# Lower tap diagonals on ACT, and LayerNorm's sums and rows at other places in TensorE's order

### What is the reference?

```python
def mixer(xn, w_in, conv_a_w, conv_b_w, conv_b_bias, ln_b_gain, ln_b_bias, w_out):
    h = jnp.einsum("btd,de->bte", xn, w_in)
    b_gate, c_gate, h_a, glu_val, glu_gate = jnp.split(
        h, [W_A, 2 * W_A, 3 * W_A, 3 * W_A + W_B], axis=-1)      # W_A = W_B = 512
    y_a = b_gate * causal_depthwise_conv(c_gate * h_a, conv_a_w)  # 3 taps
    g = glu_val * jax.nn.sigmoid(glu_gate)
    z = causal_depthwise_conv(g, conv_b_w) + conv_b_bias.astype(g.dtype)  # 31 taps
    y_b = jax.nn.silu(layer_norm(z, ln_b_gain, ln_b_bias))
    y = jnp.concatenate([y_a, y_b], axis=-1)
    return jnp.einsum("bte,ed->btd", y, w_out)
...
x = h + rms_norm(mix); x = x + rms_norm(swiglu(rms_norm(x)))    # then the second block: two layers
```

### Which lines change?

The lower diagonals of the third and fourth tap group are written by ACT, one at a time right after the high one, and no longer by DVE in one instruction. LayerNorm's sum for the mean goes behind tile 18, and DVE takes the mean ahead of tile 19's eviction. The mean's rows go behind output part 0, the sum of squares behind part 1 and the rows of the inverse deviation behind part 2, each one part earlier. DVE splits slots 23 and 25 later, ACT rounds slot 26 earlier, and GpSimd zeroes two buffers behind its second power.

```diff
-        DIAG_LO_STEP = {2: 0, 4: 1, 8: 2, 11: 3}
+        DIAG_LO_STEP = {2: 0, 4: 1}
...
 # TensorE, taps(i)
-                pe.wait_ge(g("diag_lo"), i + 1)
+                if i < 2:
+                    pe.wait_ge(g("diag_lo"), i + 1)
+                else:
+                    pe.wait_ge(g("diag_low"), TAPS_PE * (i - 1))
...
                 if j in TAP_STEP:
                     taps(TAP_STEP.index(j))
+                if j == 18:
+                    pe.wait_ge(g("z_done"), CT)
+                    ln_sums(0)
...
             out_part(0)
-            pe.wait_ge(g("z_done"), CT)
-            ln_sums(0)
-            out_part(1)
             pe.wait_ge(g("mean_done"), 1)
             ln_rows([st[:, 0, 3 + b:4 + b] for b in range(NB)])
-            out_part(2)
+            out_part(1)
             pe.wait_ge(g("zsq_done"), CT)
             pe.wait_ge(g("zc_done"), CT)
             ln_sums(1)
-            out_part(3)
+            out_part(2)
             pe.wait_ge(g("rstd_done"), 2)
             ln_rows([rstd[:, b:b + 1] for b in range(NB)])
+            out_part(3)
...
 # GpSimd
+            power(2)
             po.memset(vh[:, :, :, :].bitcast(F32), 0.0).then_inc(g("v_zero"), 1)
             po.memset(vl[:, :, :, :].bitcast(F32), 0.0).then_inc(g("v_zero"), 1)
-            power(2)
...
 # ACT, in the loop that writes the diagonals
                         act.activation(arh[:, d:d + P], ident, ACT.Copy, scale=cwr[:, c_:c_ + 1].bitcast(F32)).then_inc(g("diag_hi"), 1)
+                        if i >= 2:
+                            act.wait_ge(g("cw_split"), 1)
+                            act.activation(arl[:, d:d + P], ident, ACT.Copy, scale=cwl[:, c_:c_ + 1]).then_inc(g("diag_low"), 1)
...
             hi(24)
             hi(25)
+            hi(26)
             for i in range(CT):
                 act.wait_ge(g("lnt_done"), i + 1)
...
-            hi(26)
             hi(27)
...
 # DVE
+            mean = st[:, 0, 3:5]
...
+                if j == 19:
+                    v.wait_ge(g("ln_sum"), 1)
+                    v.tensor_scalar(mean, bank[7][:, 0:NB], 1.0 / WA, None, ALU.mult).then_inc(g("mean_done"), 1)
                 evacuate(j)
...
-            lo(23)
-            v.wait_ge(g("ln_sum"), 1)
-            v.tensor_scalar(mean, bank[7][:, 0:NB], 1.0 / WA, None, ALU.mult).then_inc(g("mean_done"), 1)
             v.wait_ge(g("ln_bcast"), 1)
             for i in range(CT):
                 v.tensor_tensor(zb[:, i, :], zb[:, i, :], bank[7][:, 0:T], ALU.subtract).then_inc(g("zc_done"), 1)
+            lo(23)
             lo(24)
-            lo(25)
             v.wait_ge(g("ln_sum"), 2)
             v.tensor_scalar(var[:, 0:NB], bank[7][:, 0:NB], 1.0 / WA, LN_EPS, ALU.mult, ALU.add).then_inc(g("var_done"), 1)
+            lo(25)
```

More of the change, by code:

```diff
@@ L624, in taps, with ln_sums, ln_rows @@
                 ins.then_inc(g("taps_done"), 1)
+            def ln_sums(p_):
+                for b in range(NB):
+                    for i in range(CT):
+                        src = zb if p_ == 0 else zsq
+                        ins = pe.matmul(bank[7][:, b:b + 1], src[:, i, b * P:(b + 1) * P], onec[:, 0:1],
+                                        start=i == 0 and b == 0, stop=i == CT - 1, skip_group_check=True)
+                ins.then_inc(g("ln_sum"), 1)
+            def ln_rows(factors):
+                for b in range(NB):
+                    ins = pe.matmul(bank[7][:, b * P:(b + 1) * P], factors[b].broadcast_to([P, P]), ident, start=b == 0,
+                                    stop=b == NB - 1, skip_group_check=True)
+                ins.then_inc(g("ln_bcast"), 1)
             kt_outer("in", xi, lambda k: pe.wait_ge(g("xt_lo"), k + 1), TM, 0,
@@ L1886, in _ @@
                 joined += 1
-            mean = st[:, 0, 3:5]
-            lo(23)
-            v.wait_ge(g("ln_sum"), 1)
-            v.tensor_scalar(mean, bank[7][:, 0:NB], 1.0 / WA, None, ALU.mult).then_inc(g("mean_done"), 1)
             v.wait_ge(g("ln_bcast"), 1)
```

### What does the profiler show before the change?

One profiled execution on the slowest core, in us unless ns is written; L12 is line 12 of the kernel. 1 busy time (PEld: TensorE's weight loads), 2 busy tenths in 40 slices (PEclk: granted clock), 3 DMA queues, 4 the chain that ended last, 5 costly groups with the idle time before them and its releaser, 6 DMA issues. The chain is left out here.

```text
span 985.4 us, 17828 instructions
## 1 busy us (share of the span) xinstructions
PE 937.8 (95%) x6188; PEld 849.8 (86%) x6188; DVE 722.9 (73%) x1425; ACT 545.7 (55%) x1077; POOL 58.5 (6%) x53
## 2 busy tenths in 40 slices
PE   6999889999999999879999999999799999999997
PEld 5999888888899999877888888889687888888886
DVE  4999566887866566576788887567888768888652
ACT  4771265656544455666556665444486656665442
POOL 1048300000000010000000000001000000000000
PEclk9999799999999999888999999999789999999998
DMA  9343353676566637401666666675320457666661
GB/s 236 112 114 103 107 149 91 199 211 187 171 192 177 187 113 209 118 1 40 174 191 193 190 191 178 177 193 168 93 87 1 133 153 210 187 192 189 186 181 43
DMA packets 275315, 148.49 MB, mean 151 GB/s; under 512 B 5961, under 2 KB 273210, under 8 KB 275258
## 3 DMA queue, kind: packets, MB, share of 16 engines
q1 hardware_dynamic: 274330, 146.02, 51.4%
q0 software_dynamic: 608, 1.52, 0.6%
q10 hardware_dynamic: 320, 0.20, 0.1%
HBM read 146.39 MB, written 1.06 MB: 150 GB/s over the span
## 5 line engine op out<-in xcount | busy, mean ns | idle before, releaser
L492 PE MATMUL bank<-x,whi 128*128 128x512 f32 x1184 | 408.5, 397 | 4.3 <-DVE wlo L1668 3.3
L491 PE MATMUL bank<-x,wlo 128*128 128x256 f32 x1036 | 289.6, 280 | 0.0
L1536 DVE TENSOR_TENSOR wlo<-raw,whi 128x1024 fp32r<-128x1024 f32 (+3 forms) x184 | 203.2, 1121 | 73.1 <-ACT whi L1117 72.9
L492 PEld LDWEIGHTS bank<-x,whi 128*128 128x128 f32 x1184 | 213.1, 188 | 47.1 <-DVE wlo L1668 4.2
L1117 ACT CAST whi<-raw 128x1024 fp32r<-128x1024 f32 (+3 forms) x184 | 175.0, 964 | 62.5 <-PE bank L477 39.2
L491 PEld LDWEIGHTS bank<-x,wlo 128*128 128x128 f32 x1036 | 195.3, 189 | 6.4
L1668 DVE TENSOR_TENSOR wlo<-raw,whi 128x1024 fp32r<-128x1024 f32 x108 | 131.9, 1221 | 20.9 <-ACT whi L1199 20.9
L475 PE MATMUL bank<-x,whi 128*128 128x256 f32 (+1 forms) x428 | 129.2, 302 | 14.2 <-DVE un L2128 5.4
L476 PE MATMUL bank<-x,whi 128*128 128x256 f32 (+1 forms) x428 | 126.0, 294 | 0.0
L477 PE MATMUL bank<-x,wlo 128*128 128x256 f32 (+1 forms) x428 | 125.8, 294 | 0.0
L492 PE MATMUL bank<-ar,whi 128*128 128x512 f32 x352 | 123.5, 398 | 0.0
(11 more groups left out here) (222 smaller groups left out, 1449.4 us busy)
## 6 DMA issues: line engine op xcount, KB each, us to landing
raw<-in_ffn_w_gate SPq DMA_DIRECT2D x44, 512.0 KB, 4.6
raw<-in_ffn_w_up SPq DMA_DIRECT2D x44, 512.0 KB, 4.6
raw<-in_ffn_w_down SPq DMA_DIRECT2D x32, 448.0 KB, 4.2
raw<-in_w_gate SPq DMA_DIRECT2D x22, 512.0 KB, 4.6
raw<-in_w_up SPq DMA_DIRECT2D x22, 512.0 KB, 4.3
raw<-in_w_in SPq DMA_DIRECT2D x20, 512.0 KB, 4.0
raw<-in_even_w_in SPq DMA_DIRECT2D x18, 512.0 KB, 4.6
raw<-in_ffn_w_down SPq DMA_DIRECT2D x16, 512.0 KB, 4.5
```

The source lines that it names most:

```text
L491: pe.matmul(o[:, 0:T], w[1], x[:, 0], start=False, stop=False, skip_group_check=True)
L492: ins = pe.matmul(o[:, 0:2 * T], w[0], x, start=first, stop=last, skip_group_check=True)
L1536: ins = v.tensor_tensor(l_, x, h_.bitcast(F32), ALU.subtract)
```

### What were the times without the change?

| | before |
|---|---|
| median of 3 runs | 983.83 us (983.08 to 986.28) |
| profiled execution | 987.18 us, span 985.4 us |
| TensorE (PE) busy | 937.8 us, 95% |
| DVE busy | 722.9 us, 73% |
| ACT busy | 545.7 us, 55% |
| GpSimd (POOL) busy | 58.5 us, 6% |
| mean granted TensorE clock | 0.971 of full speed |

### What did the forecast say?

The prediction took VectorE (DVE) to bound the kernel where the change acts; gaps 2.3, clock 4.9 and the wait 2.2 sum to 9.4 us, taken as 9, giving 975 us, range 971 to 980 us.

### Faster or slower?

Change in run time: -0.88%.

| | before | after |
|---|---|---|
| median | 983.47 us (983.08 to 986.28, 4 runs) | 975.83 us (974.11 to 976.91, 4 runs) |
| profiled execution | 987.18 us, span 985.4 us | 974.11 us, span 972.3 us |
| mean granted clock of it | 0.971 | 0.984 |

The ratio is 0.9912, with a 95% interval of 0.9889 to 0.9936: the kernel became faster by 7.6 us by the medians and by 8.7 us by the ratio, and the interval reaches from 6.3 to 10.9 us.

What follows compares the result with a forecast made beforehand.

Steps and rivals of the forecast that it cites:

- Of the 2.8 us of gaps at output part 0 about 2.3 us go: After the last input tile: sums behind tile 18 fill TensorE's queue while DVE catches up, removing about 2.3 of 2.8 us.
- Only about 2 us of DVE's relief reach the last tile: Input projection: DVE drops two diagonal products but meets TensorE at tiles 13 and 16; about 2 of nearly 5 us arrive.
- ACT's 30 more writes fit into its idle time: Tap groups three and four: 30 writes of 0.31 us, about 9 us, fit idle stretches; groups ready 5 and 7 us early.
- The 2.2 us wait ahead of output part 4 goes: LayerNorm: inverse deviation's rows precede the fourth output part, whose 24 products, about 2.9 us, cover scaling and SiLU; 2.2 us saved.
- 4.9 us come back from the clock: LayerNorm stage: without long gaps the clock stays at 2.4 GHz instead of 0.50, 0.50, 0.82 over 3, 5, 5 us.
- The forecast's way to the other side: ACT's longer blocks delay a weight split or taps by several us, the clock falls twice; 987 us; slower given 0.05.

### Why was the prediction right, and which terms were off?

The forecast was 975 us, 9 us below the median that it started from; 975.83 us was measured, 7.6 us less by the medians and 8.7 us by the ratio. Its mechanism was right: the kernel is faster because, between the input projection and the second half of the output projection, TensorE hardly waits for DVE any more, and because in the traced execution its clock no longer falls there.

The stage in which this happens runs from the start of the input projection's tile loop to the variance behind the output projection. In one trace of each kernel it takes 106.6 us instead of 116.8 us. About 5.6 us of that are waits and order at an unchanged clock: the kernel before needs 112.24 us for the stage when extra products keep TensorE busy in its gaps and the clock stays at 1.00. The rest, 4.6 us in that execution, is the clock.

| stage in one traced execution | us | granted clock in it |
|---|---|---|
| before, three executions | 116.82, 116.52, 115.14 | down to 0.50, 0.53 and 0.70 at 107 to 115 us |
| before, gaps filled with idle products | 112.24 | 1.00 |
| diagonals on ACT alone | 111.16 | 0.66 at 120 to 125 us |
| new order alone | 109.85 | 0.66 at 100 to 105 us |
| changed, deviation's rows put back | 109.28 | 1.00 |
| changed | 106.60 | 1.00 |

The clock falls behind the last of three gaps inside and ahead of output part 0 (0.58, 0.91 and 1.29 us, 2.8 us in all). In TensorE's timeline of the kernel before (start, duration, idle time in front) the products behind the second gap still take 0.28 us each, and those behind the third 0.42 us:

```profile
104.44 0.39 PE L475 MATMUL bank<-x,whi 128*128 128x256 f32 x1 [0.91 <-DVE x L1854]
...
105.13 0.28 PE L477 MATMUL bank<-x,wlo 128*128 128x256 f32 x1
106.70 0.58 PE L475 MATMUL bank<-x,whi 128*128 128x256 f32 x1 [1.29 <-DVE x L1854]
107.08 0.42 PE L476 MATMUL bank<-x,whi 128*128 128x256 f32 x1
```

Point by point:

- *Of the 2.8 us of gaps at output part 0 about 2.3 us go.* Right: one wait of 0.3 us is left. What follows went up by more, 2.9 us: the mean's sums, 1.7 us of TensorE time, now lie ahead of output part 0 where it would wait for DVE, and the last operand comes 1.2 us earlier.
- *Only about 2 us of DVE's relief reach the last tile, since DVE meets TensorE at tiles 13 and 16.* About right: DVE did wait there, 0.62 and 0.65 us, and 1.07 us at tile 19, behind the sums. With the diagonals alone on ACT the last operand came 2.4 us earlier. In the changed kernel it came 1.2 us earlier, for tile 19, now behind the sums, ends later, and with the new order alone it came 2.0 us later.
- *ACT's 30 more writes fit into its idle time.* Right: they follow each other at 0.29 us, the third group was ready 5.0 us before its taps, and TensorE waits for none of them.
- *The 2.2 us wait ahead of output part 4 goes.* Right: with the deviation's rows put back behind output part 3 the 2.2 us wait is back, the stage is 2.7 us longer, and the median is 977.88 us, 2.05 us above that of the changed kernel.
- *4.9 us come back from the clock.* The mechanism is shown in the stage; the size is the term that was mis-sized. It was read from a single execution, of 987.18 us, slower than every timed run (the slowest took 987.07 us), and taken off a median of 983.83 us. Up to output part 4, the stretch that the term covers, the lower clock cost 4.6 us in that execution, but 3.1 and 1.6 us in two more traces of the same kernel. In these two a second fall, behind the 2.2 us wait, cost another 1.2 and 1.3 us, which the forecast had at nothing. The three traces average 3.9 us for the whole stage.

With 3.9 us for the clock and 5.6 us for the rest the stage would give 9.5 us, and the interval of the measurement, 6.3 to 10.9 us, holds that as well as the 7.6 us of the medians, which leave only about 2 us for the clock (about 3 us by the ratio).

The timed runs explain part of the difference. Of those with a mean granted clock of at least 0.982, the kernel before took 980.5 to 981.4 us (11 of 28 runs) and the changed one 974.1 to 976.0 us (3 of 4), 5.5 us apart by their medians, close to the 5.6 us of waits and order. An estimate from the traces: apart from the stage and the second block's attention the two later traces of the kernel before take 739.6 and 739.9 us, so a run of 981 us, whose span is 1.8 us shorter, with the shorter attention of 126 us has some 113 to 114 us left for the stage, and the lower clock cost it 1 to 2 us. No such run was traced.

So the near hit is in part luck: waits and order gave 5.6 us where the forecast had 2.3 + 2.2 = 4.5 us, and the clock gave less than its 4.9 us. The total also holds what the change leaves alone. The clock falls in the second block's attention as well, and there one execution takes 126 us and another 130 us, in the kernel before as in some of its variants; with four runs of the changed kernel such differences do not average out. The kernel before with its gaps filled warns of the same: its stage was 4.6 us shorter, its median, 982.54 us, was not clear of that of the kernel before.

Each half of the change is worth something alone. The diagonals alone gave 3.4 us (ratio 0.9965, 0.9944 to 0.9986), the new order alone 5.9 us (0.9940, 0.9915 to 0.9965), together 9.3 us, against 8.7 us for the whole by the same measure; the intervals are too wide to say whether they add up. In the stage, where the three traces of before average 116.2 us, they save 5.0 and 6.3 us in one trace each and the whole 9.6 us, less than their sum. Both shrink the same gaps, and each alone leaves a gap, behind which the clock fell (2.17 us ahead of output part 4, 1.5 us ahead of the sums).

The forecast's way to the other side, ACT's longer blocks delaying a weight split or the taps, did not come: from 20 to 175 us the trace of the changed kernel lists waits of TensorE on DVE alone, of 0.2 to 1.1 us, and up to the end of the output projection only the 0.3 us for the last mixer operand.

### What carries over to other kernels?

Where one engine lags behind TensorE at the end of a stage, look for TensorE work that is ready by then (here 1.7 us of sums) and queue it ahead of the wait; and put a product that starts a long chain on other engines one block earlier, so that the next block covers the chain. Read the granted clock behind every group of short waits, as they can cost more than their own length: 2.8 us of gaps cost 1.6 to 4.6 us more here, and a single wait of 2.2 us behind them nothing, or 1.2 to 1.3 us more. Idle products in the gaps kept the clock up in the stage here, but the time of the kernel did not fall. But take the size of such a loss from several executions, and the value of a change from its medians, since the clock can fall elsewhere in the same run.

### What did the runs show of the hardware that I had not expected?

The clock's fall is not the same in every execution of one kernel. Behind the same three gaps (0.57 to 0.58, 0.90 to 0.91 and 1.29 us in all three traces) the windows from 107 to 115 us read 0.50 and 0.50, 0.64 and 0.53, or 0.70 and 0.84, and a wait of 2.2 us left the clock at 1.00 in one execution and was followed by 0.67 and 0.66 in two others. Of the six traces that have this wait, the variants included, the clock fell behind it in three. The levels are 1.2 and 2.4 GHz; a value between them is a window that holds both.

The Trainium skill, page "TensorE: Matmul & The Clock Gate", section "Part 1: The HAM clock gate (the "warmup" mystery)", says that a monitor of TensorE's activity halves the clock after idling, and that the number of slow products at a kernel's start differs from run to run. The traces show the halving, with windows at 0.50, behind three gaps of at most 1.29 us with products between them, and once behind a single gap of 1.48 us; they show the like variation for a fall in the middle of a kernel.

GpSimd's power of the variance took 1.96 to 1.97 us where a DVE subtraction of two SBUF operands runs beside it, and 1.05 us where DVE is idle. In the changed kernel, GpSimd and DVE:

```profile
110.65 1.97 POOL L1043 TENSOR_TENSOR rstd<-var,mhalf 128x4 f32<-128x4 f32 x1 [16.38 <-DVE var L1904]
```

```profile
110.49 1.21 DVE L1541 TENSOR_TENSOR wlo<-raw,whi 128x1024 fp32r<-128x1024 f32 x1
```

It ended at 112.6 us, 0.6 us before its rows started at 113.19 us, and so cost nothing. The Trainium skill, page "SBUF — State Buffer", section "SBUF: two separate sides", says that GpSimd and a DVE instruction with two SBUF inputs share a pair of ports that one of them holds for its whole instruction; the 0.9 us here agree with that, but no run took the subtraction away alone.
